# First projection weights loaded one stage earlier, and an up projection opened with factors from the stage before

**Trace summary.** How to read it: one execution, slowest core, us unless ns; L and a number is a source line. 1 busy time by engine, 2 the same in 40 slices (tenths; PEclk the granted TensorE clock), 3 DMA queues, 4 the chain that set the end, 5 groups by cost and what they waited for, 6 DMA issues and landing times. The chain is left out here.

```text
span 4403.5 us, 86067 instructions
## 1 busy us (share of the span) xinstructions
PE 4140.6 (94%) x34147; PEld 3960.0 (90%) x34147; DVE 2276.8 (52%) x3010; ACT 1734.5 (39%) x3046; POOL 996.5 (23%) x782
## 2 busy tenths in 40 slices
PE   7999998998987999899887889999999999999995
PEld 6999997887987999899875677999999999999995
DVE  5666565765446444433336544444454545555465
ACT  5863332555213222321115434534343444444443
POOL 2444212432344444343211222000000000000001
PEclk9999999999998999999999999999999999999998
DMA  2223687566421221442202126556566666676776
GB/s 89 79 89 94 169 223 197 141 171 162 142 62 51 77 79 69 132 142 78 54 21 101 30 89 137 162 153 171 161 176 169 180 175 181 181 192 179 213 208 218
DMA packets 976769, 594.14 MB, mean 135 GB/s; under 512 B 114977, under 2 KB 934786, under 8 KB 976530
## 3 DMA queue, kind: packets, MB, share of 16 engines
q1 hardware_dynamic: 906480, 530.25, 42.8%
q10 hardware_dynamic: 60162, 30.09, 2.6%
q0 software_dynamic: 9888, 30.45, 2.1%
HBM read 493.67 MB, written 96.63 MB: 134 GB/s over the span
## 5 line engine op out<-in xcount | busy, mean ns | idle before, releaser
L2955 DVE TENSOR_TENSOR experts_w<-experts_raw,experts_w 128x1024 fp32r<-128x1024 f32 x352 | 415.8, 1221 | 149.5 <-ACT experts_w L2919 149.5
L210 PE MATMUL experts_pa<-experts_hx,experts_w 128*128 128x264 f32 (+6 forms) x1408 | 412.2, 293 | 4.9 <-DVE experts_w L2955 4.9
L210 PE MATMUL experts_pd<-experts_hid,experts_w 128*128 128x264 f32 (+6 forms) x1408 | 410.5, 292 | 0.0
L210 PE MATMUL experts_pb<-experts_hx,experts_w 128*128 128x264 f32 (+6 forms) x1408 | 409.2, 291 | 0.4 <-DVE experts_w L2955 0.4
L212 PE MATMUL experts_pa<-experts_hx,experts_w 128*128 128x264 f32 (+6 forms) x1408 | 409.4, 291 | 0.0
L211 PE MATMUL experts_pa<-experts_hx,experts_w 128*128 128x264 f32 (+6 forms) x1408 | 409.2, 291 | 0.0
L211 PE MATMUL experts_pd<-experts_hid,experts_w 128*128 128x264 f32 (+6 forms) x1408 | 408.9, 290 | 0.0
L212 PE MATMUL experts_pd<-experts_hid,experts_w 128*128 128x264 f32 (+6 forms) x1408 | 408.6, 290 | 0.0
L212 PE MATMUL experts_pb<-experts_hx,experts_w 128*128 128x264 f32 (+6 forms) x1408 | 408.4, 290 | 0.0
L211 PE MATMUL experts_pb<-experts_hx,experts_w 128*128 128x264 f32 (+6 forms) x1408 | 408.0, 290 | 0.0
L210 PE MATMUL ffnup_pm<-ffnup_x_hi,ffnup_w 128*128 128x272 f32 x1232 | 359.5, 292 | 32.9 <-DVE ffnup_x_lo L1688 20.7
(11 more groups left out here) (494 smaller groups left out, 11177.8 us busy)
## 6 DMA issues: line engine op xcount, KB each, us to landing
experts_raw<-in_moe_w SPq DMA_DIRECT2D x352, 512.0 KB, 4.7
experts_raw<-in_moe_w SPq DMA_DIRECT2D x128, 704.0 KB, 5.9
projected<-proj_out SPq DMA_DIRECT2D x48, 544.0 KB, 3.8
proj_w<-in_gdn_w_in ACTq DMA_DIRECT2D x48, 512.0 KB, 4.0
ffnup_raw<-in_ffn_w SPq DMA_DIRECT2D x44, 512.0 KB, 4.6
ffndown_w<-in_ffn_w SPq DMA_DIRECT2D x32, 704.0 KB, 4.5
mixout_w<-in_gdn_w_out SPq DMA_DIRECT2D x32, 512.0 KB, 3.6
ffndown_raw<-hidden SPq DMA_DIRECT2D x44, 272.0 KB, 3.8
```

The costliest lines, as they stand in the source:

```text
L210: pe.matmul(out, as_r(w_hi), as_r(x_hi), start=first, stop=False, skip_group_check=resumed)
L2955: dve.tensor_tensor(as_r(w[:, u, 1, x, 0:KD, :]), raw[:, x, u, 0:KD, :], w[:, u, 0, x, 0:KD, :], ALU.subtract).then_inc(split[x][u], 1)
```

**Old kernel.**

| what | value |
|---|---|
| median of three runs | 4407.46 us (4406.83 to 4410.40) |
| profiled execution: its own time | 4404.99 us |
| profiled execution: span | 4403.5 us |
| TensorE matmul busy, share of span | 4140.6 us, 94% |
| VectorE, ScalarE, GpSimd busy | 52%, 39%, 23% |
| TensorE's waits for VectorE's `ffnup_x_lo`, 1284 to 1400 us | 20.7 us in 2 waits, the longest 14.0 |
| TensorE's wait for GpSimd's `ffnup_w`, same stretch | 6.9 us |
| TensorE busy and granted clock, 1310 to 1360 us | 24.0 of 50.0 us, 0.67 |
| TensorE busy and granted clock, 1360 to 1420 us | 60.0 of 60.0 us, 1.00 |

**Reference program.**

```python
def _rmsnorm(x, g):
    return x * lax.rsqrt(jnp.mean(x * x, axis=-1, keepdims=True) + EPS) * g

def _gdn_layer(x, norm_g, w_in, w_conv, ..., w_out, conv_state, s0):
    h = _rmsnorm(x, norm_g)
    proj = h @ w_in
    ...
    return x + o.reshape(B, T, V_DIM) @ w_out, new_conv, S

def _dense_ffn(x, g, w1, w3, w2):
    h = _rmsnorm(x, g)
    return x + (jax.nn.silu(h @ w1) * (h @ w3)) @ w2
```

**Patch.** The load stage gets three more transfers (weights of the projection's units 0 and 1, and the gate weights) behind its fourth frame tile, and rounds the two units' weights; the projection stage begins with VectorE's split of them and two dummy products in place of seven. The mixer's output stage takes the norm of the first token half as soon as that half's squares are summed, scales, rounds and lowers B11 and B21 during its second half, and hands them over. The up projection then starts with product 1 of units 0 and 1, product 2 of both, and goes on with the rest of unit 0 and of unit 1, while it makes the other five factors; unit 1 takes another corner bank of PSUM. Weights are waited for by halves.

```diff
 # load_stage, sync queue, after the fourth frame tile
+                    if t == XIN - 1:
+                        for u in range(2):
+                            sp.dma_start(first["w"][:, u, :, :], io["gdn_w_in"][0][:, u * P:u * P + P].rearrange("(k p) c -> p k c", p=P)).then_inc(first_w_loaded[u], 16)
+                        sp.dma_start(first["wba"][:, :, :], io["gdn_w_in"][0][:, CONV_CH + V_DIM:].rearrange("(k p) c -> p k c", p=P)).then_inc(first_gates_loaded, 16)
 # load_stage, ScalarE
+                    if t in (5, 6):
+                        u = t - 5
+                        act.wait_ge(first_w_loaded[u], PRE + 16)
+                        act.activation(as_r(first["w_hi"][:, u, :, :]), first["w"][:, u, :, :], ACT.Copy)
 # project_stage: TensorE, GpSimd, ScalarE, VectorE
-                keep_busy(pe, m, pm[:, 0, 0, :], 7)
+                keep_busy(pe, m, pm[:, 0, 0, :], 2)
-                lower(0, 0)
-                lower(0, 1)
-                for u in range(2):
-                    load(0, u)
-                for u in range(2):
-                    round_next(0, u)
+                for u in range(2):
+                    act.sem_inc(w_loaded[u], 16)
+                    act.sem_inc(w_rounded[u], 1)
+                for u in range(2):
+                    dve.wait_ge(w_rounded[u], PRE + 1)
+                    dve.tensor_tensor(as_r(w_lo[:, u, :, :]), first["w"][:, u, :, :], w_hi[:, u, :, :], ALU.subtract).then_inc(w_split[u], 1)
 # order of the up projection's products
+SEQ = [(0, 1), (1, 1), (0, 2), (1, 2)] + [(0, p) for p in (7, 5, 6, 4, 3)] + [(1, p) for p in USUAL if p > 2] + [(n, p) for n in range(2, KF) for p in USUAL]
+AHEAD_X = (B11, B21)
+NEXT_PLAIN = {B11: T1, B21: T4}
 # ffn_up_stage, TensorE
-                for b, (c, n) in enumerate(BLK):
-                    last = pe.matmul(pm[:, b, 0, 0:n], ...C_ONES..., m["squares"][:, c:c + n], start=True, stop=True)
+                for b in range(2):
+                    last = pe.matmul(pm[:, 3, b, 0:SET], ...C_ONES..., m["squares"][:, HALF + b * SET:HALF + (b + 1) * SET], start=True, stop=True)
-                keep_busy(pe, m, pm[:, 3, 1, :], 10)
+                keep_busy(pe, m, pm[:, 2, 1, :], 4)
 # ffn_up_stage, VectorE
-                dve.reciprocal(inverse, rooted_norms[:, :]).then_inc(inverted, 1)
...
+                sum_w(0, S1)
+                sum_w(0, S3)
+                dve.wait_ge(rooted, PRE + 1)
+                dve.reciprocal(inverse[:, second], rooted_norms[:, second]).then_inc(inverted, 1)
+                dve.wait_ge(inverted, PRE + 1)
+                scale(T2, 0)
+                scale(B22, KQ)
+                dve.wait_ge(x_scaled, PRE + 2 * KQ)
+                mix(T3, B22, T2, 1)
+                mix(T1, T2, T1, 2)
+                lower_x(T3, 1)
+                mix(T2, B22, T1, 3)
+                sum_w(0, S2)
+                lower_x(T1, 2)
+                sum_w(0, S4)
+                mix(T4, T4, T2, 4)
+                gate_first(1)
+                lower_x(T2, 3)
+                lower_x(T4, 4)
+                lower_x(B22, 5)
 # add_product_stage (mixout alone has given), TensorE, ScalarE, VectorE
+                        if given and h and k == kt - 3:
+                            pe.wait_ge(gathered, PRE + KD)
+                            for b, (c, n) in enumerate(HBLK):
+                                last = pe.matmul(pn[:, b, 0:n], ...C_ONES..., m["squares"][:, c:c + n], start=True, stop=True)
+                            last.then_inc(norms_summed, 1)
+                    if given and h:
+                        act.wait_ge(norms_summed, PRE + 1)
+                        act.activation(half_norms..., pn[:, :, 0:HALF // 2], ACT.Sqrt, ...).then_inc(rooted, 1)
+                        for i in range(2, PAIRS):
+                            for u in range(2):
+                                weights(h, i, u, 0)
+                                weights(h, i, u, 1)
+                                for k in range(4 * (i - 2) + 2 * u, 4 * (i - 2) + 2 * u + 2):
+                                    c, at = factor_of(k)
+                                    act.wait_ge(scaled, PRE + k + 1)
+                                    act.activation(as_r(given["hi"][c][:, at, :]), given["plain"][NEXT_PLAIN[c]][:, at, :], ACT.Copy).then_inc(next_rounded, 1)
+                    for t in range(2, KD):
+                        add(1, t // 2, t % 2)
+                        for k in range(2 * t - 4, min(2 * t - 2, KD)):
+                            scale_next(k)
+                        for k in range(max(2 * t - 6, 0), min(2 * t - 4, KD)):
+                            lower_next(k)
```

More of the change, by code:

```diff
@@ L219, in split_weights, with load_stage @@
     eng.tensor_tensor(as_r(w_lo), w, w_hi, ALU.subtract).then_inc(split, 1)
-def load_stage(nc, m, io, hT):
+def load_stage(nc, m, io, hT, first):
     XIN = 4
@@ L240, in load_stage @@
         x_copied, gain_l = [st.sem(f"x_copied{h}") for h in range(2)], st.sem("gain_loaded")
+        first_w_loaded = [st.sem(f"first_w_loaded{u}") for u in range(2)]
+        first_gates_loaded = st.sem("first_gates_loaded")
         tiles_x = [io["x_prompt"][0, s:s + n, :] if s < PROMPT else io["x_sample"][0, :, :] for s, n in TILES]
@@ L383, in substitute, with project_stage @@
         step(dve.tensor_reduce(solved[:, :, i, 0:i], t, AX.X, ALU.add))
-def project_stage(nc, m, hT, io):
+def project_stage(nc, m, hT, io, first):
     NC, NQK = CONV_CH // P, 2 * HK
@@ L392, in project_stage @@
     with Stage(nc, "proj") as st:
-        w, w_hi, w_lo = (st.sb(n, [P, 2, KD, P]) for n in ("w", "w_hi", "w_lo"))
+        w, w_hi, w_lo = first["w"], first["w_hi"], st.sb("w_lo", [P, 2, KD, P])
         xpad, acc = st.sb("xpad", [P, 2, PADW]), st.sb("acc", [P, 2, PADW])
@@ L410, in project_stage @@
         ones_r = st.sb("ones_r", [P, P])
-        wba, wba_hi, wba_lo = (st.sb(n, [P, KD, 2 * HV]) for n in ("wba", "wba_hi", "wba_lo"))
+        wba, (wba_hi, wba_lo) = first["wba"], (st.sb(n, [P, KD, 2 * HV]) for n in ("wba_hi", "wba_lo"))
         gb, ea = st.sb("gb", [P, NT, 2, HV]), st.sb("ea", [P, HV])
@@ L425, in project_stage @@
         cst = lambda n: m["const"][:, n * P:(n + 1) * P]
-        gw_loaded, gw_rounded, gw_split, gate_channels, gate_copied, gate_turned, gv, gown, ga = (st.sem(n) for n in (
-            "gates_w_loaded", "gates_w_rounded", "gates_w_split", "gate_channels", "gate_channels_copied", "gate_tokens", "gates_vector", "gates_own", "gates_scalar"))
+        gw_rounded, gw_split, gate_channels, gate_copied, gate_turned, gv, gown, ga = (st.sem(n) for n in (
+            "gates_w_rounded", "gates_w_split", "gate_channels", "gate_channels_copied", "gate_tokens", "gates_vector", "gates_own", "gates_scalar"))
         cum, ended, last_ready, rows_turned, rows_copied, columns, spread, rows_stored = (st.sem(n) for n in (
@@ L1453, with ffn_up_stage @@
 NPROD = len(FACTORS)
-def ffn_up_stage(nc, m, w1, w3, gain):
+SEQ = [(0, 1), (1, 1), (0, 2), (1, 2)] + [(0, p) for p in (7, 5, 6, 4, 3)] + [(1, p) for p in USUAL if p > 2] + [(n, p) for n in range(2, KF) for p in USUAL]
+AHEAD_X = (B11, B21)
+NEXT_PLAIN = {B11: T1, B21: T4}
+def ffn_up_stage(nc, m, w1, w3, gain, given):
     UNITS = KF
-    order = lambda n: USUAL if n else OPENING
-    place = lambda n, product: NPROD * n + order(n).index(product)
+    SPLIT_ORDER = (T3, T1, T2, T4, B22)
+    place = lambda n, product: SEQ.index((n, product))
+    weights_of = lambda g: (SEQ[g][0], FACTORS[SEQ[g][1]][0])
     with Stage(nc, "ffnup") as st:
@@ L1467, in ffn_up_stage @@
         for c in range(NPROD):
-            x_hi.append(st.sb(f"x_hi{c}", [P, KQ, HALF]))
+            x_hi.append(given["hi"][c] if c in AHEAD_X else st.sb(f"x_hi{c}", [P, KQ, HALF]))
+            if c in given["lo"]:
+                plain.append(given["plain"].get(c))
+                x_lo.append(given["lo"][c])
+                continue
             with nc.sbuf_tensor(f"ffnup_plain{c}", [P, KQ, HALF], F32) as own:
@@ L1476, in ffn_up_stage @@
         two = lambda n: [st.sem(f"{n}{u}") for u in range(2)]
-        raw_loaded = two("raw_loaded")
+        raw_loaded = [two(f"raw_loaded{u}_") for u in range(2)]
         w_summed, w_rounded, w_split, multiplied = (st.sem(n) for n in ("w_summed", "w_rounded", "w_split", "multiplied"))
         norms_summed, rooted, inverted = st.sem("norms_summed"), st.sem("rooted"), st.sem("inverted")
-        x_scaled, x_mixed, x_rounded, x_split_pool, x_split_dve = (st.sem(n) for n in ("x_scaled", "x_mixed", "x_rounded", "x_split_pool", "x_split_vector"))
+        x_scaled, x_mixed, x_rounded, x_split = (st.sem(n) for n in ("x_scaled", "x_mixed", "x_rounded", "x_split"))
         p1_copied, c11_taken, u2_ready, u3_ready, c22_ready, c21_ready, c12_ready, silued, gated, stored = (st.sem(n) for n in (
@@ L1485, in ffn_up_stage @@
         first, second = slice(0, HALF), slice(HALF, TOK)
+        halves_of = {A11: (0,), A21: (0,), S3: (0,), A12: (1,), A22: (1,), S1: (0, 1)}
```

(135 more changed lines are left out.)

35 lines of the change are left out of this document (9 added, 26 removed).

**Estimate beforehand.** TensorE, 94% busy, was taken to bound the kernel, so only its idle time at the two openings counts. From 4407.5 us, less 3 (projection) and 26 (up projection), plus 1 (norm products), came 4380 us, range 4369 to 4393.

**Outcome.** New time over old: 0.9935, so faster.

The kernel takes 4380.15 us (median of four runs, 4377.01 to 4383.40), the kernel before 4407.49 us beside it: a ratio of 0.9935, 95% interval 0.9923 to 0.9947, or 27.3 us less. The profiled execution's span fell by 26.7 us.

What follows compares the result with a forecast made beforehand.

Steps and rivals of the forecast that it cites:

- all 18 us before the first product: Up projection before the change: first product waits for inverse (7.0 us) and eight scalings (11.0 us), starting at 1307.9.
- The opening wins 26 us: Up projection's start: first product about 1295, unit 0 ends near 1340, unit 1 by 1360 instead of 1385.9; 26 us won.
- allowance of 4 us for contention at the end of unit 1: Up projection: five dense products end unit 1 near 1356, later with contention, at 1360.
- Four products without a break, then 10 us of wait for T3: Up projection: four products run unbroken from about 1295 to 1307; T3 comes near 1317, leaving a 10 us wait.
- VectorE's chain paces the rest: Up projection: after T3, the other four factors follow every 3 to 6 us and unit 0 ends near 1340.
- The projection wins 4.8 us and pays 2 us in the load stage: Projection's first product near 50 instead of 54.8; roundings and earlier weight transfers cost about 2 us; net 3 us won.
- The mixer's output stage pays about 1 us: Stage before the up projection: scaling fits VectorE's idle 7.7 us per 12.1 us tile; two norm products cost about 1 us.
- The feared way to slower: Mixer's output stage: waiting ScalarE delays weights, six tiles lose 6 us each, GpSimd stretches VectorE; about 4418 us, slower 0.02.

**Why the prediction was right, and which steps were off.**

The forecast was 4380 us, in a sum of three terms: 3 us won in the projection, 26 us in the up projection's opening, 1 us lost to two extra norm products. Measured were 4380.15 us. That it fits to 0.2 us is luck, as the runs spread over 6 us and the steps inside the terms missed by up to 5.3 us; that the opening carries the win, by the path forecast, is not.

The main cause is the early factors. Before, the up projection could start no product until the inverse norms (7.0 us) and the first of its scalings (11.0 us for eight) were done and GpSimd had lowered factor pieces and weights in turn; the prediction put all 18 us before the first product, but 14 us stood there (1293.96 to 1307.91), as that product began on the first scaled pieces. With the two factors of the first token half, B11 and B21, made in the preceding stage its first product started 6.4 us into the stage instead of 19.1 us. From the stage's first matmul to ScalarE's copy after the first product of unit 2 (the third of its 22 units) the kernel before needed 100.1 us, the changed one 75.4 us. With these two factors alone made at the opening again, and all else as changed, that stretch was 93.2 us and the kernel took 4397.79 us: 17.6 us of the 27.3 us are theirs.

- *The opening wins 26 us:* 24.7 us. The size held, but a step inside it did not. Unit 0 was to end some 51 us into the stage (1340, with a start at 1288.8) and ended at 56.5 us. The prediction's allowance of 4 us for contention at the end of unit 1 covered most of that. Two things made most of the difference. Three of VectorE's 2.42 us operations on a factor took 3.50 us, 3.2 us in all, each while GpSimd lowered weights. And after a wait of 4.8 us TensorE ran a product and two more at granted clocks of 0.70 and 0.79, between its levels of 1.2 and 2.4 GHz; the two alone took 8.2 us, and 6.7 us in traces in which they ran at 1.00.
- *Four products without a break, then 10 us of wait for T3 (the first of the five factors still made in the stage):* 8.1 us, with T3's product 27.2 us into the stage (forecast 28). The prediction counted the two products of unit 1 as fill and did not price them alone. Put back behind unit 0, they cost 2.5 us in that stretch; the time was 4381.65 us, 1.5 us more, with overlapping runs. I had expected 6.0 us, two products, before that run. The 6.1 us do go into the wait, but with unit 1 in front VectorE's chain, which ends unit 0, was 2.9 us longer, and 0.7 us of new waits came behind unit 0.
- *VectorE's chain paces the rest:* right. With its 3.5 us inverse moved into a wait for weights, T3's product came 2.05 us earlier and the stretch took 71.9 us. That is 3.5 us less than in the changed kernel's trace, but 1.5 us of this is a clock of 1.00 instead of 0.79 in unit 0's last two products, and the same up projection with the inverse unmoved had 1.00 there in another trace (74.0 us), so 2.1 us are the inverse's.
- *The projection wins 4.8 us and pays 2 us in the load stage:* the load stage was 1.0 us longer (46.61 to 47.63). The first product's matmul stands at 50.4 us, near the 50 forecast, but it took 1.3 us behind dummies that ended at 51.4 us, and those behind it began at the low clock. That is 3.3 us at the product's third block (55.93 to 52.67), near the 3 us forecast. How much lasts is open: the next stage started only 1.5 us earlier on the mean of the traces, while without this part alone the kernel took 4385.19 us, 5.0 us more, with overlapping intervals.
- *The mixer's output stage pays about 1 us:* right in size. The two norm products put off the products behind them by 0.9 us. The whole stage's products took 196.0 us from first to last instead of 194.9, but also 195.7 us in the kernel that makes no early factors there. The factors' work did fit VectorE's idle time: 2.8 us of scaling and lowering per tile, with 5.1 us still idle.

The feared way to slower, ScalarE holding back the mixer's weights while it waits for scaled factors, did not come: the tiles kept their 12.1 us. Its price was not added up either: six tiles of 6 us on 4380 us make 4416 us, and the 2 us more of its 4418 us have no term.

Between the up projection and the end, unchanged stages differ by a few microseconds from trace to trace (the down projection lasted 275.3 us before and 277.6 us after, the stages behind it were shorter), so the 24.7 us of the opening and the 27.3 us of the medians agree only within that.

**What to carry to other kernels.**

When a stage opens with TensorE idle, list what its first product needs and ask which part of it depends on only half of the data that the stage before still makes: that part can move into the other engines' idle time there, and here it was worth 17.6 us. Price a reordering that fills a wait by the length of the products moved less what it adds to the chain that ends the wait: here 6.1 us of products, less 2.9 us on VectorE's chain and 0.7 us of new waits, left 2.5 us. Then look for work of the chain that can be done during its own wait for data, as the inverse could (2.1 us). And before a difference of a microsecond or two in one trace is given a cause, look for another trace of the same code: here the clock alone moved the opening by 1.5 us.

**What the runs showed of the hardware.**

- VectorE's operations on two tensors waited out GpSimd's subtractions. A mix of 2.42 us took 3.50 us when it began at 1313.28, just behind a GpSimd subtraction from 1313.15 to 1314.50: 2.42 us and the 1.22 us that were left of it make 3.64. The Trainium skill's page "SBUF — State Buffer", section "SBUF: two separate sides", calls the pair of ports that the two share "an exclusive lock, not a bandwidth split"; the trace agrees, within 0.15 us. Eight scalings in a row took 5.66 us with no GpSimd subtraction among them (unit 0's products first), 6.69 us with one (the changed kernel) and 7.73 us with two (the inverse moved ahead): 1.03 us for each. The inverse, with one tensor as input, was not held up: 3.54 us for 544 columns while GpSimd worked from 1297.59 to 1298.87, and 6.95 us for 1088 columns in the kernel before, where GpSimd stood still.
- TensorE's clock differed from trace to trace of the same code. After a wait of 4.83 us the changed kernel ran a product at a granted 0.70 and the next two at 0.79 (8.2 us for the two); with load and projection stages as before and the same up projection, after the same wait, it was 0.65 and then 1.00 (6.7 us).
- Two dummies (four matmul passes whose result nobody uses) after a 5.0 us idle took 3.75 us, 0.94 us each on the mean. Behind its first matmul the product after them had two of about 0.5 us against 0.34 us later, and in the three other traces of this opening none, five and five. Fourteen passes had left it at 0.34 us from the second matmul on.
